# One subtraction moved into the last scan, picks handed out from quarter 4 to 39, final tiles scaled one at a time

## The edit

The lower part of U for quarter 4 is computed in the last scan, between its second search for maxima and the search for their indices. The steps of the first five tiles of picks are spread over quarters 4 to 39 instead of 0 to 35; the quarter of the first dots and of the row of x they use (constants that follow from `FIRST_QUARTERS`) move by four, and the blocks of marks by one. In the last group, tiles 0 to 3 of the result are scaled one by one after additions 2 to 5 instead of all four after addition 5.

```diff
--- before.py
+++ after.py
@@ -59,7 +59,7 @@
 PITCH = NKEY * P
 QUARTERS = QB * NB
 FIRST_PICKS = 1 + HT
-FIRST_QUARTERS = 36
+FIRST_FROM, FIRST_QUARTERS = QB, 40
 LAST_PICK = QUARTERS - 6
 X_BLOCK = FIRST_QUARTERS // QB - 1
 X_QUARTER = FIRST_QUARTERS + 4
@@ -115,7 +115,7 @@
 def picks_done(Q):
     first = FIRST_PICKS * STEPS_PICK
     if Q < FIRST_QUARTERS:
-        return first * (Q + 1) // FIRST_QUARTERS
+        return first * max(0, Q + 1 - FIRST_FROM) // (FIRST_QUARTERS - FIRST_FROM)
     return min(NT * STEPS_PICK, first + (NT * STEPS_PICK - first) * (Q + 1 - FIRST_QUARTERS) // (LAST_PICK - FIRST_QUARTERS))
 
 
@@ -132,7 +132,7 @@
 
 
 def hot_quarter(n):
-    return 21 + n * 3 // 2
+    return 22 + n * 3 // 2
 
 
 def dots_done(Q):
@@ -1060,6 +1060,12 @@
             nc.vector.tensor_copy(iota2[:, :, :], iota.unsqueeze(2).to_broadcast([P, NKEY, 2]))
 
 
+            def low_wide(Q):
+                r = Q % QB
+                dve.wait_ge(hx_ready, Q + 1)
+                nc.vector.tensor_tensor(lx[r][:, :, :], xraw[:, r, :, :], hx[r][:, :, :].bitcast(F32),
+                                        ALU.subtract).then_inc(lx_ready, 1)
+
             def scan(m):
                 sv = ps[:, 4 + 2 * (m % 2):6 + 2 * (m % 2), :].rearrange("p b (n k) -> p (b n) k", k=NKEY)
                 for n in range(NT):
@@ -1076,16 +1082,12 @@
                 for n in range(NT):
                     nc.vector.max(s16[:, n, m, 8:16], swork[:, n, :])
                 dve.drain()
+                if m == HP - 1:
+                    low_wide(QB)
                 for n in range(NT):
                     nc.vector.max_index(i16[:, m % 2, n, 8:16], s16[:, n, m, 8:16], swork[:, n, :])
                 dve.drain()
                 nc.vector.tensor_copy(i16p[:, :, m, :, :], i16[:, m % 2, :, :].unsqueeze(3).to_broadcast([P, NT, TOPK, 2]))
-
-            def low_wide(Q):
-                r = Q % QB
-                dve.wait_ge(hx_ready, Q + 1)
-                nc.vector.tensor_tensor(lx[r][:, :, :], xraw[:, r, :, :], hx[r][:, :, :].bitcast(F32),
-                                        ALU.subtract).then_inc(lx_ready, 1)
 
             for m in range(HP):
                 if m >= HP - 2:
@@ -1266,7 +1268,7 @@
 
             marked = 0
             for Q in range(QUARTERS):
-                if Q >= QB:
+                if Q > QB:
                     low_wide(Q)
                 picked(Q)
                 if Q == X_QUARTER:
@@ -1317,9 +1319,10 @@
                     dst = acc[:, HT + k % HT, (k // HT) * 512:(k // HT + 1) * 512]
                     nc.vector.tensor_tensor(dst, dst, ps[:, 2 + k % 4, :], ALU.add).then_inc(op_free, 1)
                     rows(GC + k)
-                    if last and k == 5:
-                        dve.wait_ge(fg_in, 16)
-                        final_tiles(0, HT, 1)
+                    if last and 2 <= k < 2 + HT:
+                        if k == 2:
+                            dve.wait_ge(fg_in, 16)
+                        final_tiles(k - 2, k - 1, 1)
 
             def final_tiles(n0, n1, roots):
                 dve.wait_ge(f_root, roots)
```

## The computation

```python
q = (xb @ w_q).reshape(T, PEER_HEADS, 2, PEER_QDIM // 2)         # 8 heads, two halves each
s = jnp.einsum('thpc,hpkc->thpk', q, sub_keys)                   # 16 score tables of 128 keys
top_s, top_i = lax.top_k(s, PEER_TOPK)                           # best 16 of each
cand = top_s[:, :, 0, :, None] + top_s[:, :, 1, None, :]
best_s, best_c = lax.top_k(cand.reshape(T, PEER_HEADS, -1), PEER_TOPK)
ids = i1 * N_KEYS + i2                                           # 8 x 16 experts of a token
g = jax.nn.softmax(best_s, axis=-1)
act = jax.nn.gelu(jnp.einsum('td,thkd->thk', xb, u_tab[ids]), approximate=False)
h = h + jnp.einsum('thk,thkd->td', (g * act), v_tab[ids])
...
return rms_norm(h, final_norm_g)
```

## The kernel as it stood

| what | value |
|---|---|
| time, median of 3 runs | 3067.08 us (3059.66 to 3067.62) |
| profiled execution, own time / span | 3048.87 / 3047.0 us |
| TensorE (PE) busy | 2825.3 us (93%) |
| VectorE (DVE) busy | 2341.7 us (77%) |
| ScalarE (ACT) / GpSimd (POOL) busy | 975.8 us (32%) / 1605.1 us (53%) |
| DMA | 685.16 MB, mean 225 GB/s |
| `low_wide`, line 1087: first and last start | 744.8 and 1446.3 us, 128 times |
| `dot`, line 1257: first and last start | 972.7 and 1445.0 us, 128 times |

### One profiled run, no edit

One profiled execution on the slowest core, in us unless ns is written; L12 is line 12 of the kernel. 1 busy time (PEld: TensorE's weight loads), 2 busy tenths in 40 slices (PEclk: granted clock), 3 DMA queues, 4 the chain that ended last, 5 costly groups with the idle time before them and its releaser, 6 DMA issues.

```text
span 3047.0 us, 33748 instructions
## 1 busy us (share of the span) xinstructions
PE 2825.3 (93%) x12016; PEld 2152.9 (71%) x12016; DVE 2341.7 (77%) x3821; ACT 975.8 (32%) x1335; POOL 1605.1 (53%) x1235
## 2 busy tenths in 40 slices
PE   7999699999799999999799999999999999999998
PEld 3546544788578887887677777777777777777776
DVE  2787853578998888896587878787887878787886
ACT  2014232211256656663232222222232312232233
POOL 1999300110024656663476667676766666666640
PEclk9999599999899999999999999999999999999999
DMA  3111010212557999999887878787888878787883
GB/s 118 42 42 56 1 42 1 84 41 90 184 154 249 325 329 330 332 352 364 322 309 249 304 265 300 263 304 268 283 284 278 297 264 291 254 306 277 305 292 145
DMA packets 253976, 685.16 MB, mean 225 GB/s; under 512 B 31984, under 2 KB 97648, under 8 KB 248432
## 3 DMA queue, kind: packets, MB, share of 16 engines
q0 software_dynamic: 104448, 335.81, 32.2%
q1 hardware_dynamic: 83568, 313.65, 28.4%
q10 hardware_dynamic: 65792, 33.56, 3.8%
HBM read 611.60 MB, written 71.30 MB: 224 GB/s over the span
## 4 chain that ended last, share of the span: by engine, by line
PE 46%; DVE 28%; DMA 9%; issue 6%; another core or an unknown queue 4%; DVEq 3%; POOL 2%; ACT 1%; SPq 0%; ACTq 0%; POOLq 0%
PE ps L1627 18%; DVE ps L1240 9%; PE ps L1619 8%; DMA vring<-in_u_tab,idsA 6%; PE ps L1550 6%; DVE hnT L921 3%; PE ps L1478 3%; PE ps L1387 2%; PE ps L1592 2%; DMA u_raw<-in_uT 2%; DVE ul L1213 2%; DVE lx L1087 2%; POOL vring L542 1%; DVE vring L1257 1%
## 5 line engine op out<-in xcount | busy, mean ns | idle before, releaser
L554 POOL DMA_INDIRECT vring<-in_v_tab,idsA x512 | 560.4, 1094 | 422.3 <-DVE ps L1240 262.1
L1240 DVE SCALAR_TENSOR_TENSOR ps<-vring,hsel,ps 128x1024 f32<-128x1024 f32 x508 | 652.0, 1283 | 16.3 <-issue 1.2
L529 POOL DMA_INDIRECT hsel<-hidden,idsE x384 | 435.3, 1134 | 124.9 <-issue 110.8
L1619 PE MATMUL ps<-xh,uh 128*128 128x512 f32 x1024 | 417.6, 408 | 54.8 <-DVE ul L1213 43.6
L1627 PE MATMUL ps<-vh,wh 128*128 128x512 f32 x1024 | 403.3, 394 | 27.0 <-DVE wl L1307 24.8
L1619 PE MATMUL ps<-xh,ul 128*128 128x512 f32 x1024 | 412.7, 403 | 13.2 <-issue 13.0
L1619 PE MATMUL ps<-xl,uh 128*128 128x512 f32 x1024 | 409.8, 400 | 12.3 <-issue 12.1
L1627 PE MATMUL ps<-vh,wl 128*128 128x512 f32 x1024 | 405.3, 396 | 0.0
L1627 PE MATMUL ps<-vl,wh 128*128 128x512 f32 x1024 | 403.9, 394 | 0.0
L1318 DVE TENSOR_TENSOR acc<-acc,ps 128x512 f32<-128x512 f32 x256 | 174.9, 683 | 258.8 <-remote 143.2
L859 ACT CAST vh<-v_raw 128x1024 fp32r<-128x1024 f32 x128 | 133.8, 1045 | 739.3 <-remote 654.7
(11 more groups left out here) (188 smaller groups left out, 4997.6 us busy)
## 6 DMA issues: line engine op xcount, KB each, us to landing
xraw<-in_uX SPq DMA_DIRECT2D x128, 512.0 KB
u_raw<-in_uT SPq DMA_DIRECT2D x128, 512.0 KB
v_raw<-in_v_tab SPq DMA_DIRECT2D x128, 512.0 KB
gates<-gbuf ACTq DMA_DIRECT2D x16, 2048.0 KB
gt<-gates SPq DMA_DIRECT2D x32, 1024.0 KB
hidden<-hst SPq DMA_DIRECT2D x93, 256.0 KB
wqbuf<-in_w_q SPq DMA_DIRECT2D x16, 512.0 KB, 3.7
vring<-in_v_tab,idsA POOLq DMA_INDIRECT x512
```

Of the source, the lines that this page charges most:

```text
L529: nc.gpsimd.indirect_dma_start(out=hsel[:, n, k:k + 1], out_offset=None, in_=hidden_items, in_offset=bass.IndirectOffsetOnAxis(ap=idsE[:, ...
L554: nc.gpsimd.indirect_dma_start(out=vring[q % VS][:, :], out_offset=None, in_=v_rows, in_offset=bass.IndirectOffsetOnAxis(ap=idsA[:, n, k:k ...
L1240: nc.vector.scalar_tensor_tensor(out=bank2(6), in0=vring[slot][:, :], scalar=w, in1=bank2(6), op0=ALU.mult, op1=ALU.add).then_inc(cb_done, 1)
L1619: last = mm(ps[:, c % 2, :], w[:, c % 2, k, :], xx[:, k, :], start=k == 0 and w is uh and xx is xh[1], stop=k == DK - 1 and w is ul)
```

## Timing with the edit

About level: a run takes 0.46% more time than it did.

The changed kernel takes 3073.71 us in the median of 13 runs (3064.53 to 3089.12), the kernel before 3059.53 us in 13 (3057.01 to 3067.62). The ratio of changed to before is 1.0046, with a 95% interval of 1.0031 to 1.0061: slower by about 14 us, 9 to 19. The profiled execution of before is about 11 us under its own median, so its span and the span after are not set against each other; stages are.

What follows compares the result with a forecast made beforehand. It took TensorE, first waiting for quarter 4's lower part and full from 1000 us, as the bound, with DMA at 0.98 too. Lead 10 - 4 + 0.7 gave about 7 us less: 3060 us, from 3048 to 3070.

Steps and rivals of the forecast that it cites:

- An early start of quarter 4, about 15 us: After the last scan: quarter 4's subtraction, moved ahead of the scan's last indices, lets quarter 4 begin about 15 us earlier.
- A lead of about 10 us at quarter 40: Quarters 4 to 39: the picks still fill a nearly full VectorE, so about 10 us of the early start remains.
- Dots some 12 us later, as 22 us for four quarters less a lead of 10 us: Dots start at quarter 45 instead of 41: four quarters of about 5.5 us, less the lead, some 12 us later.
- A charge of 4 us for that: Quarters with dots: fitting 128 dots into 82 quarters instead of 86 costs about 4 us of the lead, leaving 6.
- The other side, put at 3075 us: Gathered rows and later x reload bind the stage: lead lost, first group waits some 8 us; slower had chance 0.12.
- About 0.7 us at the end: Last group: four tiles scaled one by one fit between additions instead of one 4.87 us piece, gaining about 0.7 us.

## Afterwards

### Why the prediction missed

The changed kernel was forecast about 7 us faster (3060 us) and came out at 3073.71 us, about 14 us slower than before. The forecast was reckoned from 3067.08 us, a median of three runs; with 13 runs the kernel before stands at 3059.53 us, so the time itself misses by 14 us and the difference by 21. The main cause is the later start of the dots with gathered rows. From first to last dot it took 472 to 473 us whether they had 82 or 86 quarters, the last subtraction of the quarters stands behind the last dot, and the change let the dots begin 11.3 us later: the last one came 12.4 us later and the first product of the groups 14.2 us later.

- **An early start of quarter 4, about 15 us:** right. The subtraction starts 14.5 us earlier, and the single wait of 16.3 us is gone.
- **A lead of about 10 us at quarter 40:** wrong there. VectorE's lead was 9.3 us at quarter 36, but quarter 40's subtraction came 4.4 us later than before (961.97 for 957.53 us), since the changed kernel was still finishing the picks of the first five tiles. On TensorE the lead was 7.2 us at quarter 40 and 4.4 us at quarter 48: up to 950 us nine smaller waits on lower parts, 11.9 us in all, took the place of four waits of 20.8 us. With the picks spread over quarters 4 to 35, so that the dots start at quarter 41 again, and the rest of the change kept, the kernel takes 3056.04 us, the same median as the kernel before beside it and a ratio of 0.9983 (0.9967 to 1.0000). That is some 5 us, between 0 and 10, for the early start and the tail together.
- **Dots some 12 us later, as 22 us for four quarters less a lead of 10 us:** the difference was 11.3 us (984.0 for 972.7 us), but by luck. From quarter 41 to quarter 45 VectorE took 16.5 us, the lead at quarter 41 was 0.7 us, and the first dot came 3.3 us behind its quarter's subtraction instead of 7.8 us, because its row was there (the kernel before had waited 6.63 us for it).
- **A charge of 4 us for that:** this is the step that failed. It took the 128 dots for work that could be packed into 82 quarters at a small price, and gave no working for the 4 us, though the figures it named, a DMA share of 0.98 and 78.5 us of waiting for rows of U, pointed at the gathers. The dots had no room, in the kernel before already: with half of its gathers left out they took 439.4 us instead of 472.3, and the quarters ended 20.7 us earlier. A late start then costs its whole length and loses the lead as well. The kernel before with nothing changed but the dots four quarters later shows it: the first dot 12.8 us later, the last 12.5 us later, ratio 1.0048 (1.0028 to 1.0067), about 15 us.
- **The other side, put at 3075 us:** its first half, that the gathered rows bind the whole stage and the lead is lost, is what happened. Its second half, the reload of x, did not cost the time: with the dots back at quarter 41 and the reload still one block later the loss was gone, and the first product of the groups waited 0.68 us, for ScalarE, before and after. That 3075 lies so near to 3073.71 us is luck: it was 8 us on top of 3067.08, and 14 were measured.
- **About 0.7 us at the end:** right. From the sixth to the eighth addition of the last group it took 5.54 us in the changed kernel and 6.24 us in the kernel before; with the dots alone moved it took 6.24 us too.

What makes the dots take 472 us is the round of their three buffers, some 11 us: in the changed kernel a gather lands 8.1 us after its issue in the mean, the row then waits 1.2 us for VectorE, the dot takes 1.2 us, and 0.6 us later the buffer's next gather is issued. Why the landing takes 8 us was not shown. With half of the streamed U left out the share of the DMA engines fell from 0.96 to 0.88 (1000 to 1400 us), the landing to 7.4 us, and the dots took 464.7 us. With half of the gathers left out, TensorE was busy in full from 1000 to 1200 us in the changed kernel, the quarters ended some 21 to 37 us earlier, and the changed kernel and the one before took the same time within the spread of four runs each (3034.06 and 3033.62 us). The Trainium skill, "DMA: Bandwidth & Descriptors", section "Issuing engines are not separate DMA queues", says that transfers from all issuing engines run on the same 16 DMA engines and interleave; the trace agrees in part, since less streaming did shorten the landings of the gathers, but by 0.7 us alone.

### What to carry to other kernels

Look for a chain with few buffers that an engine waits for all through a stage, here 78.5 us of VectorE's waits for gathered rows. That its last instruction stands right before the last of the stage is no proof: the order of the program puts the last dot there in every one of these kernels, also with half of the gathers left out, where it did not bind (1409.5 us, and the last subtraction at 1411.64 us, with TensorE full). What tells is that its length stays, 472 us in 82 or 86 quarters, and that it shrinks when its own work is halved. Such a chain could not be packed closer here, so its start moved its end by nearly as much (11.3 and 12.4 us), though TensorE was 98% busy from 1000 to 1400 us. When one constant places several things, check which of them sits on such a chain before using it to shift work. A stall removed from an engine ahead of the chain was worth nothing here while the chain began later: the whole change cost 14 us, the later dots alone about 15.

### What the runs showed of the hardware

Gathers of 512 KB took long to land in this stage: 8.3 us in the mean in the kernel before and 8.1 in the changed one, from the issue to the last completion record ahead of the dot, at a DMA share of 0.97 and 0.96 (1000 to 1400 us). The last three of the changed kernel on the chain that ended last took 6.25, 8.22 and 14.86 us, the last of them beside the reload of x. The Trainium skill, "DMA: Bandwidth & Descriptors", section "Anatomy of one DMA — SWDGE (gpsimd) path", fits a transfer to about 2.0 us plus its bytes over 436 GB/s, which gives an estimate of 3.2 us for 512 KB. The trace does not agree under this load, and the measured times decide. From first to last dot it took 472.0 to 473.4 us in the four kernels with all gathers and loads (the kernel before, the changed one, the kernel before with the dots alone four quarters later, and the changed one with picks and dots put back), with the traffic from 1100 to 1400 us between 328 and 338 GB/s.
